# Two more Strassen units in the last layer, and the weight sums of all six on GpSimd

### What does this kernel compute?

```python
def odd_mixer(h, w_in, w_out, cos, sin):
    proj = jnp.einsum('bsd,de->bse', h, w_in)          # 256 x 1024 by 1024 x 4096
    q, k, v, z = jnp.split(proj, _offsets(ODD_SIZES), axis=-1)
    o = moba_attention(q, k, v, cos, sin) * jax.nn.silu(z)   # 16 heads of 64, rotated q and k
    return jnp.einsum('bse,ed->bsd', o, w_out)
```

### What was edited?

The second halves of q and of k (512 outputs each: q2, q3 and k2, k3) become Strassen units Q1 and K1, and the order of the jobs behind the attention's steps changes with them. The weight sums of all six units move from VectorE to GpSimd; a unit's sums still start as the jobs b, c and d of the unit before are done, and those of V0 start during the attention of the layer before. The scale of q, which ScalarE applied when it copied q2 and q3, is put into a scaled copy of the rotation tables.

```diff
-C_FILL = {0: ["q1", "k1"], 1: ["q swap1", "ko swap1", "Z0 a", "Z0 b"], 2: ["q2", "Z0 c"],
-          3: ["k2", "q swap2", "ko swap2", "Z0 d", "silu c"], 4: ["q3", "V1 a", "V1 b"],
-          5: ["k3", "q swap3", "ko swap3", "V1 c", "V1 d"], 6: ["Z1 a", "Z1 b"], 7: ["Z1 c", "Z1 d", "silu d"],
+C_FILL = {0: ["q1", "k1"], 1: ["q swap1", "ko swap1", "Q1 a", "Q1 b"], 2: ["Q1 c", "Q1 d", "K1 a"],
+          3: ["K1 b", "q swap2", "q swap3", "K1 c", "K1 d", "ko swap2"], 4: ["ko swap3", "Z0 a", "Z0 b", "Z0 c", "Z0 d", "silu c"],
+          5: ["V1 a", "V1 b", "V1 c"], 6: ["V1 d", "Z1 a", "Z1 b"], 7: ["Z1 c", "Z1 d", "silu d"],
           8: ["part 0", "part 1"], 9: ["part 2"]}
-SEVENS = ["V0", "Z0", "V1", "Z1"]
-RAW = {0: 0, 4: 4, 5: 5}
+SEVENS = ["V0", "Q1", "K1", "Z0", "V1", "Z1"]
+RAW = {0: 0, 1: 1, 4: 4, 5: 5}
...
     seven("v0", w, 2048)
+    seven("q1", w, 512)
+    seven("k1", w, 1536)
     seven("z0", w, 3072)
-    wide("q1", w, 512, 512, "q3")
-    wide("k1", w, 1536, 512, "k3")
...
+    @block.gpsimd
+    def _(pool):
+        link = Chain(pool, shared["pool_step"])
+        def mix_weights(u, which):
...
+            for i in which:
+                x, y, op = ((q[1][0], q[1][1], ALU.add), (sums[0], q[0][0], ALU.subtract),
+                            (q[0][0], q[1][0], ALU.subtract), (q[0][1], sums[1], ALU.subtract))[i]
+                link(nc.gpsimd.tensor_tensor(sums[i], x, y, op))
+                pool.sem_inc(sig["weights_mixed"], 1)
+
+        jobs.full(pool, "a3 scores 1")
+        pool.wait_ge(sig["gated"], 1)
+        mix_weights(0, range(4))
+        for u in range(1, len(SEVENS)):
+            before = SEVENS[u - 1]
+            jobs.full(pool, f"{before} b")
+            mix_weights(u, (0, 1))
+            jobs.full(pool, f"{before} c")
+            mix_weights(u, (2,))
+            jobs.full(pool, f"{before} d")
+            mix_weights(u, (3,))
...
+        scaled_turns = [m["braw"][:, i].rearrange("p j h -> p (j h)") for i in range(2)]
+        for i, c in enumerate(("cos2", "sin2")):
+            V.tensor_scalar(scaled_turns[i], const(c), scale, None, ALU.mult)
+
-        def rope(name, x):
+        def rope(name, x, turns=None):
...
                 jobs.release(V.tensor_tensor(four, two, second, ALU.add), name)
-                mix_weights(u + 1, (0, 1))
                 jobs.evacuated(dve, name)
...
                 jobs.release(V.tensor_tensor(to(1, 0), by_two(three), by_two(second), ALU.add), name)
-                mix_weights(u + 1, (2,))
...
                 dve.sem_inc(sig["seven_made"], 1)
-                mix_weights(u + 1, (3,))
...
-        mix_weights(0, range(4))
...
-            if i == 1 + PAIR_LAG + 1:
+            if i == 2 + PAIR_LAG + 1:
                 dve.wait_ge(sig["silu"], 3)
...
-                        rope(name, qO[:, 2 * n:2 * n + 2, :])
+                        rope(name, qO[:, 2 * n:2 * n + 2, :], scaled_turns if n >= 2 else None)
...
-                gated(z[:, 0, :], c_out[:, 0, :], 3, "c heads0")
+                gated(z[:, 0:2, :], c_out[:, 0:2, :], 3, "c heads0", "c heads1")
```

More of the change, by code:

```diff
@@ L2837, in _ @@
             copy(f"final{n}", o_nat[:, 0, 256 * n:256 * n + 512], scale=token_rstd[:, 0:1])
+    @block.gpsimd
+    def _(pool):
+        link = Chain(pool, shared["pool_step"])
+        def mix_weights(u, which):
+            key = SEVENS[u].lower()
+            split = "p k (m g n) -> p k g m n" if key[0] == "v" else "p k (g m n) -> p k g m n"
+            w = [ring.arrived(pool, f"{key}.{h}").rearrange(split, g=2, m=2) for h in range(2)]
+            q = [[w[half][:, :, :, m_, :] for half in range(2)] for m_ in range(2)]
+            for i in which:
[14 more added lines that the diff above has]
+            mix_weights(u, (3,))
     @block.vector
@@ L2912, in _ @@
         scaled(lambda k: col("nfinal", k), xT, sig["x_normed"], rstd[:, 0:S])
-        def rope(name, x):
+        scaled_turns = [m["braw"][:, i].rearrange("p j h -> p (j h)") for i in range(2)]
+        for i, c in enumerate(("cos2", "sin2")):
+            V.tensor_scalar(scaled_turns[i], const(c), scale, None, ALU.mult)
+        def rope(name, x, turns=None):
             n = x.shape[1]
             b = jobs.full(dve, name)[:, 0:n * S].rearrange("p (n t) -> p n t", t=S)
-            cs, sn = (const(c).unsqueeze(1).broadcast_to([P, n, S]) for c in ("cos2", "sin2"))
+            cs, sn = (c.unsqueeze(1).broadcast_to([P, n, S]) for c in turns or (const("cos2"), const("sin2")))
             sw = swapped[:, 0:n, :]
@@ L2998, in _ @@
         residual("even out", 0, 4)
[L3000 to L3013, removed]
         def mix_tokens():
```

### What does the profiler show before the change?

How to read it: one execution, slowest core, us unless ns; L and a number is a source line. 1 busy time by engine, 2 the same in 40 slices (tenths; PEclk the granted TensorE clock), 3 DMA queues, 4 the chain that set the end, 5 groups by cost and what they waited for, 6 DMA issues and landing times.

```text
span 1622.9 us, 25361 instructions
## 1 busy us (share of the span) xinstructions
PE 1594.8 (98%) x10341; PEld 1365.0 (84%) x10341; DVE 877.1 (54%) x1706; ACT 421.7 (26%) x876; POOL 10.4 (1%) x24
## 2 busy tenths in 40 slices
PE   7999999999999999999999999999999999999998
PEld 6878867888899999878877888799999767678887
DVE  3646783232667774445793222567765564445553
ACT  3534423212200001434423201300001144511322
POOL 0100000000000000100000000000000000000000
PEclk9999999999999999999999999999999999999999
DMA  8443252441585445333342432485535815462320
GB/s 291 153 155 104 91 171 80 154 156 54 177 285 161 143 152 200 133 113 105 134 155 80 150 122 91 156 260 179 171 125 181 287 67 200 172 251 103 106 105 27
DMA packets 172374, 243.48 MB, mean 150 GB/s; under 512 B 16830, under 2 KB 95204, under 8 KB 172260
## 3 DMA queue, kind: packets, MB, share of 16 engines
q1 hardware_dynamic: 172260, 241.86, 44.3%
HBM read 240.79 MB, written 1.05 MB: 149 GB/s over the span
## 4 chain that ended last, share of the span: by engine, by line
PE 96%; DMA 1%; DVE 1%; ACT 1%; SPq 1%; issue 1%; DVEq 0%; ACTq 0%
PE psum L590 44%; PE psum L1397 25%; PE psum L601 4%; PE psum L2539 3%; PE psum L402 2%; PE psum L1173 2%; PE psum L2635 1%; PE psum L2643 1%; PE psum L435 1%; PE psum L418 1%; PE psum L1251 1%; PE psum L1223 1%; PE psum L2496 1%; PE psum L2467 1%; PE psum L624 1%; DMA ring<-in_w_in_even 1%
## 5 line engine op out<-in xcount | busy, mean ns | idle before, releaser
L590 PE MATMUL psum<-hT,ring 128*128 128x256 f32 x2448 | 544.6, 381 | 3.4 <-DMA ring<-in_w_in_even 1.9
L590 PEld LDWEIGHTS psum<-hT,ring 128*128 128x128 f32 x2448 | 461.3, 190 | 78.7 <-issue 14.8
L590 PE MATMUL psum<-uT,ring 128*128 128x256 f32 x384 | 85.6, 381 | 0.0
L1397 PE MATMUL psum<-hT,ring 128*128 128x128 f32 x704 | 82.4, 275 | 2.7 <-issue 2.7
L1397 PEld LDWEIGHTS psum<-hT,ring 128*128 128x128 f32 x704 | 80.4, 192 | 3.2 <-issue 3.2
L590 PEld LDWEIGHTS psum<-uT,ring 128*128 128x128 f32 x384 | 72.5, 190 | 10.9 <-issue 0.7
L473 DVE TENSOR_TENSOR psum<-psum,const 128x512 f32<-128x512 f32 (+3 forms) x43 | 22.3, 541 | 106.9 <-PE psum L402 101.5
L1647 ACT ACTIVATE SCR<-SCR 128x512 f32<-128x512 f32 x22 | 13.9, 630 | 220.4 <-DVEq L2141 220.4
L451 ACT ACTIVATE SCR<-psum,stats 128x128 f32<-128x128 f32 (+2 forms) x128 | 49.6, 398 | 74.9 <-DVE stats L487 71.4
L1906 DVE COPY_PREDICATED SCR<-levels,psum 128x512 f32<-128x512 uint8 x32 | 23.5, 733 | 61.6 <-PE psum L1173 60.9
L1397 PE MATMUL psum<-G,ring 128*128 128x128 f32 x400 | 47.8, 276 | 0.0
(11 more groups left out here) (503 smaller groups left out, 2574.4 us busy)
## 6 DMA issues: line engine op xcount, KB each, us to landing
ring<-in_w_in SPq DMA_DIRECT2D x48, 1024.0 KB, 7.3
ring<-in_ffn_w_gate_up SPq DMA_DIRECT2D x88, 512.0 KB, 6.0
ring<-in_w_ada SPq DMA_DIRECT2D x24, 1024.0 KB, 10.4
ring<-in_ffn_w_down SPq DMA_DIRECT2D x16, 1024.0 KB, 7.2
ring<-in_w_in_odd SPq DMA_DIRECT2D x16, 1024.0 KB, 7.8
ring<-in_w_in_even SPq DMA_DIRECT2D x10, 1024.0 KB, 7.5
ring<-in_x_w_kv SPq DMA_DIRECT2D x8, 1024.0 KB, 6.1
ring<-in_ssm_w_glu SPq DMA_DIRECT2D x8, 1024.0 KB, 6.7
```

What stands on the lines that cost most here:

```text
L590: ins = nc.tensor.matmul(b[0:width, n * S:n * S + S], w[k // 4][:, k % 4, c0[n]:c0[n] + width], tile(k), start=k == 0, stop=k == kt - 1)
L1397: ins = nc.tensor.matmul(banks[job][:, at:at + P], left, right, start=first, stop=last)
```

### What were the times without the change?

| | before |
|---|---|
| time, median of 3 runs | 1624.76 us (1624.56 to 1624.94) |
| profiled execution, its own time | 1624.7 us |
| its span in the trace | 1622.9 us |
| TensorE busy | 1594.8 us (98%) |
| VectorE busy | 877.1 us (54%) |
| ScalarE busy | 421.7 us (26%) |
| GpSimd busy | 10.4 us (1%) |
| share of TensorE in the chain that ended last | 96% |
| granted TensorE clock | 0.998 |

### What happened to the run time?

New time over old: 1.0047, so close to no change.

| | before | after |
|---|---|---|
| time, median | 1624.76 us (5 runs, 1623.59 to 1625.70) | 1631.45 us (5 runs, 1630.09 to 1632.81) |
| span of the profiled execution | 1622.9 us | 1628.3 us |
| TensorE busy | 1594.8 us | 1594.8 us |
| VectorE busy | 877.1 us | 882.6 us |
| GpSimd busy | 10.4 us | 68.7 us |

The kernel became slower: ratio 1.0047, 95% interval 1.0037 to 1.0058, or 6.7 us. The last row of the table comes from the timelines of TensorE (starts of the records of "q0" and of "odd out3": 1449.33 and 1606.80 before, 1448.03 and 1612.20 after): the last layer alone took 6.70 us more. It leaves out the first loads of the launch, which differ by a microsecond or two from one execution to the next.

What follows compares the result with a forecast made beforehand. TensorE was taken to bound the kernel: 4.0 us saved against waits of 0.7 and 2.3 made it 1.0 faster, and 2.7 counted for GpSimd's sums made it 1.7 slower. Forecast 1626.5 us, between 1623.2 and 1630.5.

Steps and rivals of the forecast that it cites:

- TensorE's work, Q1 and K1 by seven products: TensorE, last layer: a Strassen unit takes 12.8 us against 14.0 for plain products, 2.4 us gained for both.
- old wait for rotated keys, gone: TensorE, last layer: the 1.57 us wait before one pair of scores disappears.
- "ko swap2" waits for K1's store, without GpSimd: TensorE after K1 d: VectorE's queued work of some 8 us against TensorE's 7.3 makes a wait of 0.7 us.
- c4's scores wait for that rotation: TensorE after "ko swap2": c4's scores follow at once and need its rotation, a wait of 2.3 us.
- GpSimd's sums beside the rotations: From the end of K1 b: Z0's sums delay VectorE's operations, 5 to 7 us at half a chance, counted as 2.7.
- the two new waits: TensorE, third step: 0.7 us before "ko swap2" and 2.3 us before c4's scores.
- The net without GpSimd: Whole kernel, Strassen gain and old wait against the added waits: 1.0 us faster.
- the sums leaving VectorE gain nothing by themselves: Weight sums moved off VectorE: no gain, since TensorE did not wait for them.
- The price of a sum on GpSimd: GpSimd weight sums: 2.4 us each, from a tensor_scalar of a quarter of the size that took 0.597.
- the taking of turns: Beside Z0's sums: two or three VectorE operations each wait out one 2.4 us sum, 5 to 7 us more, half a chance.
- the chance of 0.37 for slower by over 0.2%: Whole kernel's outcome: slower 0.37, within 0.2% 0.56, faster by over 0.2% 0.07.
- the strongest way to slower: Last layer: taking of turns in full, 8.8 us of waits against 4.0, giving 1629.5 us.

Runs made afterwards that it cites:

- the three other kernels with the new jobs: The changed kernel with Z0's sums started after the rotation, 1623.94 us; with all sums back on VectorE, 1630.23 us; with fills replacing Z0's sums, 1624.63 us.

### Why was the prediction wrong?

The change made the kernel slower by 6.7 us (1624.76 to 1631.45, ratio 1.0047) because GpSimd's weight sums for Z0 started at the moment when VectorE had to do two rotations before TensorE could go on. Each of four rotation operations with both inputs in SBUF waited out one sum, 9.2 us where four take 2.7, and TensorE stood still for 6.16 us where it would have for 0.67. After that it ran at half its clock for a while, which cost 2.5 us more. With these sums put off until the rotations were done, and nothing else changed, the kernel took 1623.94 us, level with the kernel before, 1623.12 us in the runs beside it (ratio 1.0003, 0.9993 to 1.0012). The prediction was 1626.5 us, between 1623.2 and 1630.5.

In the table, "ko swap2" is the job on TensorE that turns k2, the first half of unit K1, for its rotation on VectorE, and c4's scores are the scores of the next pair of heads. The last layer's 6.70 us, added up from the timelines (the work term is the rest; the same sum gives -2.64 or -2.65 for it in the three other kernels with the new jobs):

| term | predicted | measured |
|---|---|---|
| TensorE's work, Q1 and K1 by seven products | -2.4 | -2.65 |
| old wait for rotated keys, gone | -1.57 | -1.57 |
| "ko swap2" waits for K1's store, without GpSimd | +0.7 | +0.67 |
| c4's scores wait for that rotation | +2.3 | +2.26 |
| GpSimd's sums beside the rotations | +2.7 | +5.49 |
| lower clock after the waits | none | +2.50 |
| sum | +1.7 | +6.70 |

- The gain on TensorE was read rightly from the rows, 2.4 against 2.65.
- Of the two new waits, 0.7 and 2.3 us, both numbers came out: with the sums out of the way they measured 0.67 and 2.26. The second was read rightly, as one rotation of three operations of 0.69. The first was luck. The prediction has VectorE come late, with some 8 us of work (two additions, two rotations, four additions) against TensorE's 7.3; but these terms add up to 6.7 (0.84 + 4.14 + 1.68), and in that trace VectorE waited for TensorE, 0.36 and 0.51 us, before K1's last additions. The 0.67 us are the one addition that must follow K1's last product (0.42) and 0.25 around it.
- The net without GpSimd, 1.0 us faster, was about right: with the sums put off, the last layer took 0.40 us more than before, of which the clock is 1.7, so 1.3 less without it.
- That the sums leaving VectorE gain nothing by themselves was right: with the old jobs and only the sums moved, the kernel was slower, 1627.27 us (ratio 1.0026, 1.0016 to 1.0036), since one sum met one rotation operation there too. Its last layer took 3.55 us more, 2.02 of them a longer wait and 1.5 the clock, which leaves nothing for a gain.
- The price of a sum on GpSimd, estimated at 2.4 us from an operation of a quarter of its size, was right: 2.35 to 2.37 us mostly. The Trainium skill (GPSIMD Engine Reference, Performance versus the Vector engine) gives an elementwise add there about twice VectorE's time; here 2.35 to 1.23, which agrees.
- The step that failed is the one that counted the taking of turns at half, "I give that half a chance and count 2.7". The mechanism, VectorE's operations each waiting out one sum, was named, with its price of 5 to 7 us, and it came in full: 6.16 - 0.67 = 5.5. It hit four operations and not two or three; they lost 9.17 - 2.74 = 6.4 us, and the 0.87 us that VectorE would have waited for TensorE took up part of that. The 1626.5 us lie between the two outcomes, 1623.8 and 1629.5, and described neither. Nor does the chance of 0.37 for slower by over 0.2% fit: the half chance was for 5 to 7 us against a net gain of 1.0, which is 0.25 to 0.37%. The Trainium skill (SBUF — State Buffer, Who interferes with whom) says that a VectorE instruction with two SBUF inputs contends with a GpSimd one that reads SBUF, and not with one that only writes. The traces agree on both sides: 1.4 to 2.7 us for an operation beside sums, and 0.69 in the kernel in which fills, which only write, stood in the sums' place.
- The second term missing was the clock, and it put the time outside the range even where the mechanism was foreseen: the strongest way to slower was given as 1629.5 us, with all of the 8.8 us of waits (8.42 measured), and nothing for TensorE running at half its clock after them, 2.5 us.

What stays open is how this change would do without any loss to the clock. In the trace of every kernel with the new jobs the clock fell during the two waits or right after them, even where they were only 0.67 and 2.26 us. With the sums put off, three of ten runs were 1.6 to 1.8 us faster than the one in the trace, which is what the clock cost there, so it may not fall each time; no trace shows that. An order that avoids the second wait was not tried.

### What carries over to other kernels?

Before moving VectorE work to GpSimd, list the VectorE instructions with two SBUF inputs that can run beside it, and see which of them TensorE waits for; start the GpSimd work behind those, not when its data are ready. Price a wait of an otherwise saturated TensorE with the slow stretch that may follow it, not with its length alone. A mechanism whose timing the timeline makes certain (here, sums that start at the moment when the rotations become due) is better given as two outcomes than as half its price.

### What did the runs show of the hardware?

TensorE's clock fell after less idling than expected. A single wait of 1.57 us before c4's scores, in the kernel before, left the granted clock at 1.00; waits of 0.67 and 2.26 us with a swap between, in the profiled run of the kernel with Z0's sums put off, were followed by 3.2 us at 0.51, and one of 3.59 us, in the kernel with only the sums moved, by 2.9 us at 0.50. The loss lay between 1.5 and 3.5 us in each of the five traces in which the clock fell.

Instructions with a single tensor input were held up too. In the kernel after, beside K1's weight sums on GpSimd (from 1505.46 to 1510.57), four tensor_scalar operations took 5.01 us where the same four took 1.01 a step later, with no sum running; TensorE was not waiting for them, so this cost nothing. Both are in this timeline of VectorE:

```profile
1505.71 5.01 DVE L513 TENSOR_SCALAR SCR<-SCR,stats 128x128 f32<-128x128 f32 x4
...
1516.24 1.01 DVE L513 TENSOR_SCALAR SCR<-SCR,stats 128x128 f32<-128x128 f32 x4
```
